# Where a transformer kernel's TensorE waits for values, for the end of attention and for the merged chunks

### Which function is being tuned?

```python
h = rms_norm(x, norm1_g) * (1 + sc1) + sh1
(aq, af_f, af_b, ai, ag, bq, bk, bv, cu, dq, dk, dv) = _split(h @ w_in, IN_SIZES)
y_a, s_fin = hgrn_mixer(aq, af_f, af_b, ai, ag, lb, hg_onorm, s0)   # recurrence; ai: its values
y_c = pool_mixer(cu, pool_w, pool_scale)
y_b = window_attn(...)        # full_attn for the prompt
y_d = natten(...)             # full_attn for the prompt
g_a, g_b, g_c, g_d = split(sigmoid(h @ w_mgate + b_mgate), 4)
merged = g_a*(y_a @ wb_a) + g_b*(y_b @ wb_b) + g_c*(y_c @ wb_c) + g_d*(y_d @ wb_d)
x = x + g1 * (merged @ w_out)
h2 = rms_norm(x, norm2_g) * (1 + sc2) + sh2
x = x + g2 * moe(h2, ...)     # router, 32 experts, top 4, one shared expert
```

### What was edited?

Three waits. PE's wait for the values moves from before the two directions of the recurrence to just before the chunk attention of the first direction. The signal that the attention has been read, which SP needs before it loads over `nat`, comes from ACT after its last copy out of the attention's banks, and PE's drain goes. The signal for `merged` becomes two: DVE gives one after unit 11 of 16, when chunks 0 to 5 are complete, and one at the end; PE waits for the first before the output product and for the second before chunk 6 of its first group.

```diff
-        merged_ready = sem("merged_ready")
+        merged_ready = sem("last_merged_chunks_ready")
+        merged_begun = sem("first_merged_chunks_ready")
...
-                pe.wait_ge(vproj_done, 1).then_inc(vproj_done, -1)
                 for r in range(2):
...
+                    if r == 0:
+                        pe.wait_ge(vproj_done, 1).then_inc(vproj_done, -1)
                     for t in range(NT):
                         pe.wait_ge(att_ready, 1).then_inc(att_ready, -1)
...
-                pe.drain().then_inc(attention_done, 1)
                 gate_of(PASSES[1], 0)
                 pe.wait_ge(ya_ready, 1).then_inc(ya_ready, -1)
...
-                pe.wait_ge(merged_ready, 1).then_inc(merged_ready, -1)
+                pe.wait_ge(merged_begun, 1).then_inc(merged_begun, -1)
                 wo = [slot(), slot()]
+
+                def out_chunk(o, c):
+                    for k in range(KC):
+                        if c == 0 and k == KC - 2:
+                            pe.wait_ge(merged_ready, 1).then_inc(merged_ready, -1)
+                        last = mm(o[:, 0:T], wview(wo[k // 4][1], 4)[:, k % 4, c:D:KC], merged[:, k, :],
+                                  k == 0, k == KC - 1, k == KC - 1)
+                    return last
                 for c in range(KC):
-                    group(v, lambda o: run(o[:, 0:T], [(wview(wo[k // 4][1], 4)[:, k % 4, c:D:KC], merged[:, k, :])
-                                                       for k in range(KC)]))
+                    group(v, lambda o: out_chunk(o, c))
...
                 tell(ya_ready)
+                act.sem_inc(attention_done, 1)
...
                 for u in range(UNITS):
                     gated(1, u)
+                    if u == UNITS - 5:
+                        dve.sem_inc(merged_begun, 1)
                 tell(merged_ready)
```

### What does the profiler show before the change?

How to read it: one execution, slowest core, us unless ns; L and a number is a source line. 1 busy time by engine, 2 the same in 40 slices (tenths; PEclk the granted TensorE clock), 3 DMA queues, 4 the chain that set the end, 5 groups by cost and what they waited for, 6 DMA issues and landing times. The chain is left out here.

```text
span 1747.1 us, 25670 instructions
## 1 busy us (share of the span) xinstructions
PE 1601.4 (92%) x8768; PEld 1004.7 (58%) x8768; DVE 527.7 (30%) x1315; ACT 406.8 (23%) x879; POOL 218.5 (13%) x178
## 2 busy tenths in 40 slices
PE   5999989999999988898889999899999998878887
PEld 2665656655676555455456656566558655545555
DVE  2056754311124111111241557442111431111113
ACT  3133235510122111111132232453001311111110
POOL 0003200000002132232100022000000013322220
PEclk8999999999998999999989999999999899999998
DMA  9612335442336999999983024416132299999993
GB/s 361 244 61 97 74 132 184 160 152 97 144 120 255 345 380 390 357 375 392 357 291 128 25 97 100 152 51 205 55 138 97 100 359 362 388 368 352 388 372 127
DMA packets 164605, 385.77 MB, mean 221 GB/s; under 512 B 20988, under 2 KB 58876, under 8 KB 163968
## 3 DMA queue, kind: packets, MB, share of 16 engines
q1 hardware_dynamic: 140976, 340.28, 52.5%
q0 software_dynamic: 16992, 24.96, 5.9%
q10 hardware_dynamic: 6512, 18.90, 2.9%
HBM read 375.42 MB, written 31.98 MB: 233 GB/s over the span
## 5 line engine op out<-in xcount | busy, mean ns | idle before, releaser
L782 PE MATMUL ab<-hT,slot 128*128 128x384 f32 x1344 | 451.1, 491 | 10.9 <-PEq L810 6.2
L782 PEld LDWEIGHTS ab<-hT,slot 128*128 128x128 f32 x1344 | 255.3, 192 | 193.5 <-issue 24.8
L782 PE MATMUL vb<-slot,arena 128*64 128x256 f32 x2560 | 304.1, 392 | 61.9 <-PEq L832 61.9
L782 PEld LDWEIGHTS vb<-slot,arena 128*64 128x64 f32 x2560 | 202.3, 141 | 146.5 <-issue 82.3
L686 POOL DMA_INDIRECT expert_sums<-arena,sum_index x72 | 112.9, 1568 | 357.1 <-POOLq L685 171.2
L2128 DVE SCALAR_TENSOR_TENSOR arena<-vb,unit_gate,arena 128x128 f32<-128x128 f32 x80 | 28.1, 351 | 379.1 <-DVEq L2127 379.1
L782 PE MATMUL ab<-slot,hT 128*128 128x384 f32 (+1 forms) x384 | 118.1, 463 | 0.0
L782 PE MATMUL vb<-nat,arena 128*64 128x512 f32 (+2 forms) x464 | 108.5, 531 | 2.1 <-PEq L953 1.6
L816 PEld LDWEIGHTS ab<-con,arena 128*128 128x128 f32 x532 | 59.8, 144 | 77.1 <-issue 75.8
L782 PE MATMUL vb<-yT,slot 128*128 128x384 f32 x288 | 103.0, 486 | 0.0
L1433 ACT ACTIVATE con<-ab,sm 128x384 f32<-128x384 f32 x64 | 37.3, 582 | 276.5 <-ACTq L1330 276.3
(11 more groups left out here) (273 smaller groups left out, 1501.7 us busy)
## 6 DMA issues: line engine op xcount, KB each, us to landing
slot<-in_w_up SPq DMA_DIRECT2D x64, 2048.0 KB
slot<-in_w_mod SPq DMA_DIRECT2D x24, 2048.0 KB
slot<-in_w_mgate SPq DMA_DIRECT2D x32, 1024.0 KB
nat<-in_w_down SPq DMA_DIRECT2D x32, 1024.0 KB, 17.8
slot<-in_w_in SPq DMA_DIRECT2D x10, 2048.0 KB
arena<-in_w_down SPq DMA_DIRECT2D x16, 1024.0 KB, 19.0
hT<-in_w_down SPq DMA_DIRECT2D x16, 1024.0 KB, 20.3
slot<-in_w_out SPq DMA_DIRECT2D x4, 2048.0 KB
```

What stands on the lines that cost most here:

```text
L782: i = nc.tensor.matmul(out, lhsT, rhs, start=start, stop=stop, skip_group_check=True)
```

### How long did it take before?

| what | value |
|---|---|
| times of the three runs | 1747.84, 1751.27, 1754.03 us |
| median | 1751.27 us |
| profiled execution, its time | 1749.02 us |
| profiled execution, its span | 1747.1 us |
| mean granted TensorE clock | 0.968 |
| PE busy | 1601.4 us (92%) |
| DVE busy | 527.7 us (30%) |
| ACT busy | 406.8 us (23%) |
| idle of PE before matmuls of line 782 into `ab`, released at line 791 | 10.2 us in 8 waits |
| the same into `vb` | 10.1 us in 6 waits |

### Faster or slower?

New time over old: 0.9945, so faster.

The changed kernel takes 1742.37 us (median of 11 runs, 1739.77 to 1746.53) against 1751.99 us for the kernel before in the same runs (1747.84 to 1754.96). The ratio is 0.9945, 95% interval 0.9934 to 0.9956: 9.6 us faster, between 7.7 and 11.6. The profiled execution took 1740.21 us, with a span of 1738.1 us and a mean granted clock of 0.972.

The account below looks back on a forecast made before the run. TensorE (PE), 92% busy, was taken as the limit around all three places. Gains of 2.0 (values), 0.5 (end of attention) and 2.9 us (merged chunks) sum to 5.4, taken as 5: 1746.2 us, between 1742.5 and 1750.0.

Parts of the forecast that it names:

- the three holes: PE's idle waits at the values, the end of attention and the merged chunks, each once per layer; 5.4 us in all.
- The values: PE's 1.07 us wait for VectorE's last copy of the values goes in each layer; counted as 2 x 1.0 = 2.0 us.
- slack of 1.43 us: Between finished recurrence operands (101.04 us) and the loads of their transposes (102.47); claimed to hold the 1.07 us gain.
- The end of attention: Drain and signal leave at most 0.75 us in layer 1; layer 0's rest is gate weights loading; 0.5 us in all.
- The merged chunks: PE's 2.08 us wait per layer before the output product goes, 0.6 us left to the drain; 2 x 1.45 = 2.9 us.
- The sum is 2.0 + 0.5 + 2.9 = 5.4 us: Whole kernel: gains at values, end of attention and merged chunks added; the chain after the last shifts whole, paced by PE.
- Some may be lost where transfers pace the experts: In the experts, transfers rather than PE may set the pace and lose some gain; 5.4 us was taken as 5.

### Why was the prediction wrong?

I forecast 5 us less, 1746.2 us (1742.5 to 1750.0); it was 9.6 us less (7.7 to 11.6), 1742.37 us, just below the range. The direction and two of the three holes were right, but the forecast gain was half of the measured one: in part because a cost of idling was left out, in part for reasons that stay open.

**The main cause.** The kernel is faster because TensorE no longer stands idle as long before its output product (the matmul of `merged` with `w_out`), nor behind the projection of the recurrence's values, and because, with the product's hole nearly gone, its clock no longer falls behind it in layer 1. Splitting the signal for the merged chunks alone brought 6.3 us (4.0 to 8.4), and undoing only that split in the changed kernel cost 4.7 us, give or take 3. Its holes are 2.7 us of that (3.54 us from the last branch to the product became 2.2 us, in both layers). In layer 1 another 1.7 us is clock: the same product took 43.34 us in all four traced kernels that had the 2.08 us hole ahead of it, with a granted clock of 0.50 (1.2 GHz) for part of it, and 41.4 to 41.7 us in all four that hadn't. Two of those four kept the wait, started the product hardly earlier (3.37 us behind the last branch, not 3.54) and only filled the hole with useless matmuls, which shows that it is the idleness, not the late start.

**The values, 2.0 us forecast: about right, but not for the reason given.** I took the wait for VectorE's last copy to cost its 1.07 us in each layer. The load of the next weights also came behind it, so each layer gained 1.24 us, 2.5 us in all; with this wait alone moved the kernel took 1748.5 against 1750.8 us (2.1 us faster, 0.2 slower to 4.6 faster). I had argued that a slack of 1.43 us ahead of the recurrence's transposes would hold the gain, as if their operands were ready at a fixed time. They aren't: VectorE's passes that finish them wait, through ScalarE, for a projection of TensorE, and moved 1.21 us earlier with it. The slack was 1.42 us after the change, so none of it was used. That no wait appeared there was luck in so far as the argument goes.

**The end of attention, 0.5 us forecast: too small to be seen in the times.** I expected 0.5 us from taking out TensorE's drain there. With that signal alone moved the kernel took 1751.9 against 1750.8 us, by the ratio between 1.9 us faster and 2.8 slower, which is no difference and doesn't exclude 0.5 us either. The holes stay without the drain, and in layer 0 they vary from 0.58 to 1.81 us between kernels that all had it. So the reading that the drain isn't what makes layer 0's hole long was right; that it is the gate's weights wasn't isolated.

**The merged chunks, 2.9 us forecast: right for the hole.** I expected the product to start while VectorE still adds into the last chunk, and 0.6 us of each 2.08 us hole to stay. It brought 2.7 us, and 0.7 us stayed in each layer; whether the drain ahead of it sets those 0.7 us, as I had assumed, wasn't isolated.

**"The sum is 2.0 + 0.5 + 2.9 = 5.4 us": the step that failed.** The holes of the values and of the product sum to 5.2 us in the two traces, and to 6.1 us with those at the end of attention, so as a sum of waits it was near. The step took a wait to cost its own length and nothing behind it. Behind the hole of 2.08 us in layer 1 the granted clock dropped to 0.50 and the matmuls there ran at half speed; that term, 1.7 us, was missing, although the trace of before shows it (the product took 43.34 us in layer 1 and 41.65 us in layer 0). I had quoted the hole of layer 0 only, where there is no such loss.

**"Some may be lost where transfers pace the experts", 0.4 us.** In the two traces 1.3 us of the lead went between the shared expert of layer 0 and layer 1 (4.70 to 3.40 us). It was more than outweighed elsewhere.

**What stays open.** 5.2 us of holes and 1.7 us of clock in the product of layer 1 make 6.9 of the 9.6 us. The holes at the end of attention may add up to 0.9 us, the difference in the two traces; by the eight traces the drain itself would account for some 0.4 to 0.6 us of it, an estimate. So 1.8 to 2.7 us of the 9.6 aren't placed (0 to 5 with the interval of 7.7 to 11.6). They may be clock, since the mean clock of the runs was higher (0.9702 after, 0.9677 before), but that isn't shown: the kernel before differed by 0.0012 between two sessions, and the places of the half clock differ from trace to trace. In one pair of traces attention gave 1.1 us in layer 0, the router and shared expert of layer 1 gave 1.6 and the last sums took 1.5 back. Nor did the filled holes show their 1.7 us in the whole time (0.8 us at the median on one base and 0.4 us on the other, with an uncertainty of about 2): in one pair of traces the gain was still there at the last sums, in the other it was gone. So the 1.7 us are shown in the product of layer 1, and not in the time of the kernel. And that the layer 0 hole cost no clock in any trace isn't explained.

### What carries over to other kernels?

Price a hole in a dense row of matmuls by the rows behind it too: compare the same group of matmuls behind the hole and elsewhere, and look at the granted clock there; here a hole of 2.08 us, of which 1.4 us could be taken out, cost 1.7 us more behind it, in one layer of two. Weigh each copy of a stage by itself, since the twin in the other layer may behave differently. Before trusting a slack, look at what the other side waits for, since it may move along. A wait for a whole tensor ahead of a product that sums over its chunks can be two waits, and a drain is worth removing only if nothing else ends the hole that it seems to cause.

### What did the runs show of the hardware?

- A stretch at half clock followed a hole of only 2.08 us in an otherwise full row of matmuls, at one place in four traces of four, and never at its twin in the other layer; behind a hole of 0.71 us there was none. It cost 1.7 us of matmul time (43.34 against 41.65 us). The clock fell 0.4 to 1.1 us after the matmuls had begun again, not in the hole.
- Useless matmuls in the hole kept the clock at 1.00 through the product in both kernels that had them, though a hole of 0.56 us stayed ahead of them.
- Executions of the same kernel differ by up to 10 us, and by about 1.0 us for each 0.001 of mean granted clock. The one profiled execution can lie at either end: the kernel with the merged chunks alone was profiled at 1752.29 us, above the median of before, while its own median was 1745.47 us. A ledger from two single traces can thus carry several microseconds that belong to neither kernel.
